# A softmax sum inverted on ScalarE, as exp of minus the logarithm with a Newton step, in place of VectorE's reciprocal

**Profile.** The page is one execution under the profiler, slowest core; times in us unless marked ns, Lnnn a source line. Parts: engine busy times, 40 slices in busy tenths (PEclk is TensorE's granted clock), DMA queues, the critical chain, the costliest instruction groups (busy, mean ns, idle before and its releaser), DMA issues.

```text
span 3022.2 us, 32970 instructions
## 1 busy us (share of the span) xinstructions
PE 2829.3 (94%) x12416; PEld 2220.6 (73%) x12416; DVE 1480.5 (49%) x1876; ACT 1189.5 (39%) x1658; POOL 1034.6 (34%) x488
## 2 busy tenths in 40 slices
PE   8999998886889999999999999999999999999999
PEld 4787876565656778887677777877777777878887
DVE  3969785554663434435453445454535554431111
ACT  3333333342343435343442544544435445332222
POOL 2545453311123332234333222333331122444443
PEclk9999999887889999999999999999999999999999
DMA  7555535515535244444623444446244543433332
GB/s 264 178 174 184 168 119 165 164 56 144 177 130 170 67 148 132 134 133 155 199 81 119 130 142 138 143 147 192 81 129 141 149 146 105 156 103 95 98 97 91
DMA packets 159902, 419.05 MB, mean 139 GB/s; under 512 B 18284, under 2 KB 20604, under 8 KB 156672
## 3 DMA queue, kind: packets, MB, share of 16 engines
q1 hardware_dynamic: 157408, 412.48, 43.9%
q10 hardware_dynamic: 2336, 4.46, 0.4%
HBM read 355.95 MB, written 60.92 MB: 138 GB/s over the span
## 4 chain that ended last, share of the span: by engine, by line
PE 61%; DVE 8%; ACT 5%; DMA 3%; issue 3%; SPq 2%; POOL 0%; ACTq 0%; DVEq 0%; POOLq 0%
PE ff_acc_ps L77 16%; PE ff_acc_ps L79 15%; PE ff_acc_ps L78 15%; PE fa_st_ps L1674 2%; PE fa_o_ps L1690 2%; PE fa_s_ps L1648 1%; PE fa_st_ps L1675 1%; DMA ff_w_raw<-in_w_gate_up 1%; PE fa_o_ps L1692 1%; PE fa_s_ps L1649 1%; PE fa_o_ps L1691 1%; DVE ff_silu L1354 1%; SPq L944 1%; PE fa_o_ps L1764 1%; PE fa_st_ps L1727 1%
## 5 line engine op out<-in xcount | busy, mean ns | idle before, releaser
L1076 POOL TENSOR_TENSOR w_lo<-ff_w_raw,w_hi 128x1024 fp32r<-128x1024 f32 (+1 forms) x326 | 770.7, 2365 | 1658.3 <-PE ff_acc_ps L79 1574.4
L77 PE MATMUL ff_acc_ps<-h_odd_hi,w_hi 128*128 128x512 f32 x1856 | 754.0, 406 | 45.0 <-DVE h_odd_lo L1359 13.1
L79 PE MATMUL ff_acc_ps<-h_odd_hi,w_lo 128*128 128x512 f32 x1856 | 739.2, 398 | 0.0
L78 PE MATMUL ff_acc_ps<-h_odd_lo,w_hi 128*128 128x512 f32 x1856 | 738.6, 398 | 0.0
L1091 ACT ACTIVATE w_hi<-ff_w_raw 128x1024 fp32r<-128x1024 f32 (+1 forms) x326 | 338.5, 1038 | 935.4 <-PE ff_acc_ps L79 729.4
L77 PEld LDWEIGHTS ff_acc_ps<-h_odd_hi,w_hi 128*128 128x128 f32 x1856 | 358.5, 193 | 153.2 <-issue 58.1
L79 PEld LDWEIGHTS ff_acc_ps<-h_odd_hi,w_lo 128*128 128x128 f32 x1856 | 357.3, 193 | 78.6
L78 PEld LDWEIGHTS ff_acc_ps<-h_odd_lo,w_hi 128*128 128x128 f32 x1856 | 358.7, 193 | 73.1 <-issue 1.9
L1384 DVE TENSOR_TENSOR fa_p_lo<-fa_probs,fa_p_hi 128x512 fp32r<-128x512 f32 x240 | 152.4, 635 | 295.4 <-ACT fa_p_hi L1125 295.2
L77 PE MATMUL ff_acc_ps<-ff_a_hi,w_hi 128*128 128x512 f32 x704 | 283.3, 402 | 4.0 <-DVE ff_gated L1591 4.0
L78 PE MATMUL ff_acc_ps<-ff_a_lo,w_hi 128*128 128x512 f32 x704 | 279.2, 397 | 0.0
(11 more groups left out here) (262 smaller groups left out, 4089.4 us busy)
## 6 DMA issues: line engine op xcount, KB each, us to landing
ff_w_raw<-in_w_gate_up SPq DMA_DIRECT2D x176, 512.0 KB, 3.8
w_raw<-in_w_in SPq DMA_DIRECT2D x74, 512.0 KB, 4.3
ff_w_raw<-in_w_down SPq DMA_DIRECT2D x64, 512.0 KB, 3.7
mod_w<-in_w_mod SPq DMA_DIRECT2D x24, 1024.0 KB, 5.3
fa_v<-v_split_dram SPq DMA_DIRECT2D x60, 384.0 KB
ff_w_raw<-in_w_out SPq DMA_DIRECT2D x32, 512.0 KB, 4.3
fa_ks_a<-ka_dram SPq DMA_DIRECT2D x60, 256.0 KB
fa_kt_a<-ka_dram SPq DMA_DIRECT2D x60, 256.0 KB
```

What stands on the lines that cost most here:

```text
L77: nc.tensor.matmul(out, hi, act_hi, start=first, stop=False)
L78: nc.tensor.matmul(out, hi, act_lo, start=False, stop=False)
L79: return nc.tensor.matmul(out, lo, act_hi, start=False, stop=last)
L1076: nc.gpsimd.tensor_tensor(w_lo[:, j % LO, wide], w_raw[:, j % RAW, wide], w_hi[:, j % HI, wide].bitcast(F32), ALU.subtract).then_inc(lo_re ...
```

**Starting point.**

- median of 3 runs: 3020.7 us (3019.48 to 3022.56)
- profiled execution: 3023.98 us, span 3022.2 us
- TensorE (PE) busy: 2829.3 us, 94%
- VectorE (DVE) busy: 1480.5 us, 49%
- ScalarE (ACT) busy: 1189.5 us, 39%
- GpSimd (POOL) busy: 1034.6 us, 34%
- mean granted TensorE clock: 0.967

**Task.**

```python
s = einsum(qb, k) * scale + cb[..., :, None] - cum[..., None, :]
s = where(k_pos[None, :] <= q_pos[:, None], s, -inf)
p = softmax(s, axis=-1)
o = einsum(p, v)
...
mix = concatenate([out_a, out_b, out_c]) @ w_out
x = x + gate1 * mix
h = rms_norm(x, norm2_gain) * (1.0 + scale2) + shift2
x = x + gate2 * ((silu(gt) * up) @ ffn_w_down)
```

**Modification.** Each of the 24 heads (4 blocks of 6) has its sum s inverted in two activations on ScalarE: y = exp(-1 * ln(s)). VectorE takes one Newton step, in two passes, and the multiply: t = s*y, then t = (t - 2)*y, then the head's output is (o * -1) * t. VectorE's `reciprocal` is gone. ScalarE's new step stands in its list where the turn's F stands. `inv_done` counts two to a head in place of one, and a tile `newton_sum` of 64x512 is new.

```diff
+                def invert_sum(U):
+                    act.wait_ge(pv_done, last_item(U) + 1)
+                    if U >= 1:
+                        act.wait_ge(fin_done, U)
+                    nc.scalar.activation(inv_sum[:], o_ps[HEAD_DIM:P, U % 2], ACT.Ln).then_inc(inv_done, 1)
+                    act.wait_ge(inv_done, 2 * U + 1)
+                    nc.scalar.activation(inv_sum[:], inv_sum[:], ACT.Exp, scale=-1.0).then_inc(inv_done, 1)
...
+                        if kind == "F":
+                            invert_sum(n)
                         if kind == "T":
                             exponentials(n)
...
                 def finish(U):
                     b, h = HEADS[U]
                     dve.wait_ge(pv_done, last_item(U) + 1)
+                    dve.wait_ge(inv_done, 2 * U + 2)
                     if U >= 1:
                         dve.wait_ge(fin_done, U)
-                    nc.vector.reciprocal(inv_sum[:], o_ps[HEAD_DIM:P, U % 2]).then_inc(inv_done, 1)
-                    dve.wait_ge(inv_done, U + 1)
+                    nc.vector.tensor_tensor(newton_sum[:], o_ps[HEAD_DIM:P, U % 2], inv_sum[:], ALU.mult).then_inc(newton_done, 1)
+                    dve.wait_ge(newton_done, 2 * U + 1)
+                    nc.vector.scalar_tensor_tensor(out=newton_sum[:], in0=newton_sum[:], scalar=-2.0, in1=inv_sum[:], op0=ALU.add, op1=ALU.mult).then_inc(newton_done, 1)
+                    dve.wait_ge(newton_done, 2 * U + 2)
                     if U >= 4 and h % 2 == 0:
                         dve.wait_ge(o_stored[U // 2 % 2], 16 * (U // 4))
-                    nc.vector.tensor_tensor(o_t[HEAD_DIM * (h % 2):HEAD_DIM * (h % 2 + 1), U // 2 % 2], o_ps[0:HEAD_DIM, U % 2], inv_sum[:], ALU.mult).then_inc(fin_done, 1)
+                    nc.vector.scalar_tensor_tensor(out=o_t[HEAD_DIM * (h % 2):HEAD_DIM * (h % 2 + 1), U // 2 % 2], in0=o_ps[0:HEAD_DIM, U % 2], scalar=-1.0, in1=newton_sum[:],
+                                                   op0=ALU.mult, op1=ALU.mult).then_inc(fin_done, 1)
```

More of the change, by code:

```diff
@@ L782, in mix_and_feed_forward @@
             p_hi, p_lo = there("fa_p_hi", [P, PB, BLK], F32R), there("fa_p_lo", [P, PB, BLK], F32R)
-            inv_sum, o_t = there("fa_inv_sum", [HEAD_DIM, BLK]), there("fa_o_t", [P, 2, BLK])
+            inv_sum, newton_sum, o_t = there("fa_inv_sum", [HEAD_DIM, BLK]), there("fa_newton_sum", [HEAD_DIM, BLK]), there("fa_o_t", [P, 2, BLK])
         region = ExitStack()
@@ L813, in mix_and_feed_forward @@
         m_turned, m_copied = sem("fa_m_turned"), sem("fa_m_copied")
+        newton_done = sem("fa_newton_done")
         st_done, p_hi_done, p_lo_done, pv_done, inv_done, fin_done = sem("fa_st_done"), sem("fa_p_hi_done"), sem("fa_p_lo_done"), sem("fa_pv_done"), sem("fa_inv_done"), sem("fa_fin_done")
```

**After the run.** New time over old: 1.0051, so slower.

The kernel after takes 3038.24 us (median of 13 runs) against 3021.2 us before: the ratio is 1.0051, 95% interval 1.0040 to 1.0062, about 15 us. It is taken over fast executions alone, without one of the 13 before that took 9572.09 us. The forecast of 3023.4 us with a range to 3030 missed it on the slow side.

A forecast was written before the change was run, and what follows sets the result against it. TensorE, busy 94% of the span, was taken to bound the kernel. To 3020.7 us it added 2.7 (about 1.7 for block 0's last heads, about 1 for blocks 1 to 3), giving 3023.4 us, range 3019 to 3030.

The forecast's parts named there:

- The work moved: At each head, VectorE's own work falls from 4.04 to about 2.1 us; ScalarE gains 3.9 us, 93 us in all.
- ScalarE's pair with its loads: Logarithm and exponential on ScalarE, each behind a table load: 1.28 + 0.69 + 1.28 + 0.63 = 3.9 us a head.
- VectorE's passes: Two added elementwise passes a head on VectorE, about 0.7 us each; the reciprocal of 3.36 us goes, the multiply stays.
- the term for blocks 1 to 3: In the attention of blocks 1 to 3, slipped evictions were to add about 1 us in all.
- two turns of lead: An attention step costs TensorE time only where its result comes later than the two turns the order gives it.
- The rival that the prediction named: ScalarE's 3.9 us delays silu or weight splits: about 0.6 us at each of 18 heads, some 3034 us; slower by over 0.2%: 0.18.
- The tail of block 0: Block 0's last two heads, back to back, are exposed where TensorE waits 6.58 us for the mix: about 1.7 us added.
- The step behind it: At the end of block 0, the first logarithm's table load of 1.28 us runs ahead of its wait.

**Why the prediction was wrong.**

The main cause of the slower kernel: each head's finish holds VectorE's in-order list for 5.34 us in place of 4.11, counted from the end of the instruction ahead of the finish to its end (median over the heads of blocks 1 to 3 that are not the last of their block). It waits there for ScalarE's logarithm, exponential and two table loads, and then runs three passes where one stood behind the reciprocal. The score maxima behind it come late, TensorE gets the two banks for its score products back late, and its waits for them grow from 4.6 to 11.2 us. The kernel before with nothing but a longer finish on VectorE, held for 5.55 us, took 3037.94 us against 3019.35, a ratio of 1.0065, with 11.1 us of these waits.

- The work moved was priced right. ScalarE's pair with its loads was put at 3.9 us a head, 93 us in all; it measured 1.28 + 0.60 + 1.28 + 0.63 = 3.8 us, and ScalarE's busy time rose by 93.7 us. VectorE's passes were put at about 0.7 us; they took 0.69, 0.68 and 0.68 us, but for the second one where GpSimd was at work.
- The step that failed is the term for blocks 1 to 3: "about 1 us for slipped evictions", from the claim that two turns of lead cover a finish that takes 6.0 us in place of 4.0. The lead was counted for exponentials and their products. The score product has no such lead: its two banks come back only through a maximum that stands in VectorE's list behind the finish. The prediction said that VectorE is blocked while it waits, and gave that no price. TensorE stopped for a score bank 8 times before, for 4.6 us, so at these places no slack was left; after, it stopped 14 times. In the traced pair the attention of blocks 1, 2 and 3 took 0.9, 6.9 and 2.9 us longer, 10.7 us where about 1 had been allowed.
- The rival that the prediction named put a loss on ScalarE: silu and weight splits pushed past their lead, 3034 us. That this lies near the measured 3038.24 is luck, as its mechanism was not at work: TensorE waited 8.3 us for silu after and 8.4 before, and 8.9 and 8.3 us for weight splits. With the same pair and loads run aside on ScalarE and VectorE left alone, the kernel took 3021.78 us, a ratio of 1.0012 with an interval that reaches zero.
- The tail of block 0 was the right place with too small a price: 1.7 us forecast, 2.6 us measured (the wait for the mix went from 6.58 to 9.17 us). The step behind it failed: it had the last head's first table load run ahead of its wait, but ScalarE stood idle for 2.29 us and started the load only behind the finish of the head before.
- The hold is a sum, and either part alone is harmless. With a second exponential in place of the logarithm, which takes away all but 3 of the 48 table loads, the changed kernel took 3020.45 us with a median hold of 2.77 us; without the two Newton passes it took 3021.19 us with 3.90 us. Both are within 0.2% of before by their intervals.

**What to carry to other kernels.**

When work moves from one in-order engine to another and the first waits for it, price the time for which the first engine's list is held, not its busy time: VectorE was 45 us less busy here and the kernel 15 us slower. Then look at what stands behind the held step in that list, and at whether the engine that sets the time already waits for it; here a small wait in the view before (4.6 us in 8 stops) was the sign that no slack was left. An idle stretch on the receiving engine answers a different question, whether that engine can take the work.

**What was not expected of the hardware.**

The second Newton pass, t = (t - 2)*y, reads two tiles in SBUF, and it is held up by GpSimd. In 7 of the 24 heads it took 1.14 to 2.40 us in place of 0.68, and 0.81 in an eighth. All eight began while a subtraction of GpSimd was running, and all ended 0.55 us after that subtraction. At the fourth head of block 2 GpSimd ended at 1860.37 + 2.39 = 1862.76 us, the pass at 1863.31. The passes with one operand in PSUM (the first Newton pass, 0.692 to 0.693 us, and the last multiply, 0.682 to 0.685) never stretched, though 9 and 4 of them ran beside GpSimd. The page before had the sign already: for the same 128x512 elements, a subtraction of two SBUF tiles (`ff_a_lo`) has a mean of 1279 ns, a product with one operand in PSUM (`ff_gated`) 686. The Trainium skill's page "GPSIMD Engine Reference", section "Specifications", says that GpSimd's SBUF interfaces are shared with VectorE, with contention for VectorE instructions that have two SBUF inputs; the trace agrees.

A finish shorter than before's gave nothing back: with a second exponential in place of the logarithm the median hold was 2.77 us, and the time that of before (ratio 1.0002). Single executions scatter by more than these differences, from 3009.47 to 3032.88 us for the 29 runs of the kernel before, so one traced pair shows the place of a loss of half a per cent, and only the timed runs its size.
